# The first two weight pairs of an input projection taken in turns by quarters of k, and three gate steps one chunk later

### What does this kernel compute?

```python
h = rmsnorm(h_res, pre_mix_g[l])
q_da, k_da, v_da, q_g, k_g, v_g, g_g, lr_g = split_cols(h @ w_in[l])
...
o_da = diff_attention(q_da, k_da, v_da, lam, da_subln_g[l], lam_init)
o_gla = gla(q_g, k_g, v_g, g_g, lr_g, gla_gate_w2[l], gla_gate_b[l], gla_norm_g[l])
y = jnp.concatenate([o_da, o_gla], axis=-1) @ w_out[l]
h_res = h_res + rmsnorm(y, post_mix_g[l])
h = rmsnorm(h_res, pre_ffn_g[l])
y = conv_ffn(h, w_up[l], conv_w[l], conv_b[l], w_down[l])
h_res = h_res + rmsnorm(y, post_ffn_g[l])
```

### What was edited?

Slots 0 to 7 take the chunks in the order pair 0 quarter 0, pair 1 quarter 0, pair 0 quarter 1, and so on; the loads of the weights and of x, and the splits of the tiles of x, follow that order. Pair 0 is evacuated in slot 6 after seven used chunks instead of in slot 5 after four. Tiles 12 to 15 of x are split in slot 1, and the squares of x and their sums move two slots on. Abs and Exp of the gates move from slot 10 to slot 11, Ln from 11 to 12, and VectorE's step that uses it from 12 to 13.

```diff
+    def part_of(c):
+        return (c % 2, c // 2) if c < 8 else (c // 4, c % 4)
...
-            for n in range(1, len(XT_PARTS)):
-                k0, k1 = XT_PARTS[n]
-                sp.dma_start(xT[:, k0:k1, :], features[:, k0:k1, :]).then_inc(xT_landed[n], 16)
-                if n > 1:
-                    load_chunk(sp, w_in_v[:, 4 * (n - 1):4 * n, 0:2 * P], 0, n - 1, True)
-            for c in range(4, IN1):
-                col = pairs[c // 4][0]
-                load_chunk(sp, w_in_v[:, 4 * (c % 4):4 * (c % 4) + 4, col:col + 2 * P], c // RAW, c % RAW, c < RAW)
+            for c in range(IN1):
+                p, quarter = part_of(c)
+                col = pairs[p][0]
+                if c % 2 == 0 and c < 8:
+                    k0, k1 = XT_PARTS[1 + quarter]
+                    sp.dma_start(xT[:, k0:k1, :], features[:, k0:k1, :]).then_inc(xT_landed[1 + quarter], 16)
+                if c > 0:
+                    load_chunk(sp, w_in_v[:, 4 * quarter:4 * quarter + 4, col:col + 2 * P], c // RAW, c % RAW, c < RAW)
...
-            for k in range(KT):
+            def x_hi(k):
                 if k in PART_OF:
                     act_e.wait_ge(xT_landed[PART_OF[k]], 16)
-                if k % 4 == 0 and k > 0:
-                    split_hi(act_e, 0, k // 4, first=True)
                 act_e.activation(a_hi[:, k, :], xT[:, k, :], ACT.Copy, scale=par_col(G_PRE + k)).then_inc(x_hi_ready, 1)
+
+            for k in range(8):
+                if k == 4:
+                    split_hi(act_e, 0, 1, first=True)
+                x_hi(k)
                 if k < 2:
                     first_half_hi(k)
+            for c in (2, 3):
+                split_hi(act_e, 0, c, first=True)
+            for k in range(8, 12):
+                x_hi(k)
...
-                if slot < 4:
-                    x_square(slot)
+                if slot == 1:
+                    for k in range(12, KT):
+                        x_hi(k)
+                if 2 <= slot < 6:
+                    x_square(slot - 2)
...
                     act_e.wait_ge(par_ready, 1)
-
+                if slot == LR_SLOT + 2:
                     for hd in range(n_gla):
                         await_evacuated(act_e, ("gates", hd))
                     link(act_e.activation(az_all, z_all, ACT.Abs))
                     link(act_e.activation(az_all, az_all, ACT.Exp, scale=-1.0))
-                if slot == LR_SLOT + 2:
+                if slot == LR_SLOT + 3:
                     act_e.activation(az_all, az_all, ACT.Ln, bias=1.0).then_inc(soft_ready, 1)
...
-            for k in range(KT):
-                if k % 4 == (2 if k < 4 else 0):
+            for k in range(8):
+                if k in (2, 4):
                     split_lo(dve, 0, k // 4)
+                x_lo(k)
+            for c in (2, 3):
+                split_lo(dve, 0, c)
+            for k in range(8, 12):
                 x_lo(k)
...
+            def evacuate_pair(p, used):
+                _, t0, kind = pairs[p]
+                a = Q0 if kind == "q" else 0
+                dve.wait_ge(chunk_used, used)
+                for m in range(2):
+                    dst, src = tile(t0 + m)[:, a:n_tok], psum[:, 2 * (p % 2) + m, 0:n_tok - a]
+                    if p < 2:
+                        dve.tensor_copy(dst, src).then_inc(tiles_evacuated, 1)
+                    else:
+                        dve.tensor_tensor(dst, src, rb[:, a:n_tok], ALU.mult).then_inc(tiles_evacuated, 1)
...
                 ahead = slot + STREAM_LEAD
+                if slot == 6:
+                    evacuate_pair(0, 7)
                 if lo_on_vector(ahead) or ahead < FIRST_LO:
                     split_lo(dve, ahead // RAW, ahead % RAW)
-                if 2 <= slot < 5:
-                    dve.wait_ge(ss_ready, slot)
-                    link(dve.tensor_tensor(x_sq_groups[:, 0], x_sq_groups[:, 0], x_sq_groups[:, slot - 1], ALU.add))
-                if slot == 4:
+                if slot == 1:
+                    for k in range(12, KT):
+                        x_lo(k)
+                if 4 <= slot < 7:
+                    dve.wait_ge(ss_ready, slot - 2)
+                    link(dve.tensor_tensor(x_sq_groups[:, 0], x_sq_groups[:, 0], x_sq_groups[:, slot - 3], ALU.add))
+                if slot == 6:
...
-                if slot == 5 or slot % 4 == 3 and slot > 3:
...
+                if slot % 4 == 3 and slot > 3:
+                    evacuate_pair(slot // 4, slot + 1)
...
-                if slot == LR_SLOT + 3:
+                if slot == LR_SLOT + 4:
 
                     dve.wait_ge(soft_ready, 1)
                     link(dve.scalar_tensor_tensor(out=z_all, in0=z_all, scalar=0.0, in1=az_all, op0=ALU.min,
...
             for slot in range(IN1):
-                p, kind = slot // 4, pairs[slot // 4][2]
+                p, quarter = part_of(slot)
+                kind = pairs[p][2]
...
-                if slot < 6:
-                    early_chunk(slot, 2 * p, t0)
+                if slot < 8:
+                    early_chunk(slot, quarter, 2 * p, t0)
```

More of the change, by code:

```diff
@@ L1608, in _, with early_chunk @@
             busy(3, N_WARM)
-            def early_chunk(j, bank, t0):
+            def early_chunk(j, quarter, bank, t0):
                 for step, (w, a) in enumerate(((w_hi, a_hi), (w_lo, a_hi), (w_hi, a_lo))):
@@ L1615, in early_chunk @@
                     for kk in range(4):
-                        k = 4 * (j % 4) + kk
+                        k = 4 * quarter + kk
                         if step == 0:
```

### What did one profiled run look like?

How to read it: one execution, slowest core, us unless ns; L and a number is a source line. 1 busy time by engine, 2 the same in 40 slices (tenths; PEclk the granted TensorE clock), 3 DMA queues, 4 the chain that set the end, 5 groups by cost and what they waited for, 6 DMA issues and landing times.

```text
span 1231.8 us, 23737 instructions
## 1 busy us (share of the span) xinstructions
PE 1209.4 (98%) x8954; PEld 1149.2 (93%) x8954; DVE 670.0 (54%) x958; ACT 603.0 (49%) x908; POOL 481.1 (39%) x222
## 2 busy tenths in 40 slices
PE   9989999999999999999999999999999999999997
PEld 8989999999999998999999999999999988888885
DVE  7664545554565338666666666666566652322324
ACT  7444545445655436644544544544544544444444
POOL 0133333332334433344444444444444444444443
PEclk9989999999999999999999999999999999999999
DMA  9635454544445564466556556556556565556651
GB/s 330 194 105 170 138 167 142 155 121 128 141 147 176 179 190 135 144 195 187 175 180 187 177 178 187 178 177 187 180 176 187 173 200 200 191 187 202 188 170 69
DMA packets 175695, 212.31 MB, mean 172 GB/s; under 512 B 6688, under 2 KB 162720, under 8 KB 175520
## 3 DMA queue, kind: packets, MB, share of 16 engines
q1 hardware_dynamic: 175216, 210.32, 55.3%
q10 hardware_dynamic: 432, 1.34, 0.3%
HBM read 209.53 MB, written 2.10 MB: 172 GB/s over the span
## 4 chain that ended last, share of the span: by engine, by line
PE 91%; DVE 5%; ACT 2%; DMA 1%; issue 1%; SPq 0%; DVEq 0%; ACTq 0%
PE psum L414 67%; PE psum L1755 18%; PE psum L1401 1%; DVE w_lo L398 1%; DMA raw<-in_w_in 1%; DVE a_lo L1234 1%; DVE a_lo L944 1%; ACT w_hi L394 1%; PE psum L1456 1%; PE psum L1566 1%; PE psum L1783 0%; PE psum L1482 0%; DVE temp L1050 0%; PE psum L1584 0%; DVE xT L1250 0%
## 5 line engine op out<-in xcount | busy, mean ns | idle before, releaser
L398 POOL TENSOR_TENSOR w_lo<-raw,w_hi 128x1024 fp32r<-128x1024 f32 x190 | 466.5, 2455 | 729.0 <-ACT w_hi L394 729.0
L414 PE MATMUL psum<-a_hi,w_hi 128*128 128x258 f32 (+1 forms) x2360 | 676.4, 287 | 4.2 <-DVE w_lo L398 1.4
L414 PE MATMUL psum<-a_lo,w_hi 128*128 128x258 f32 (+1 forms) x2360 | 674.8, 286 | 0.0
L414 PE MATMUL psum<-a_hi,w_lo 128*128 128x258 f32 (+1 forms) x2360 | 671.1, 284 | 0.0
L394 ACT ACTIVATE w_hi<-raw 128x1024 fp32r<-128x1024 f32 x391 | 411.6, 1059 | 476.2 <-PE psum L414 347.2
L398 DVE TENSOR_TENSOR w_lo<-raw,w_hi 128x1024 fp32r<-128x1024 f32 x202 | 266.7, 1321 | 419.7 <-ACT w_hi L394 418.6
L414 PEld LDWEIGHTS psum<-a_hi,w_hi 128*128 128x128 f32 x2360 | 449.3, 190 | 10.8 <-issue 5.5
L414 PEld LDWEIGHTS psum<-a_lo,w_hi 128*128 128x128 f32 x2360 | 449.5, 190 | 0.0
L414 PEld LDWEIGHTS psum<-a_hi,w_lo 128*128 128x128 f32 x2360 | 447.1, 189 | 0.1
L1292 DVE SCALAR_TENSOR_TENSOR proj<-proj,par 128x256 f32<-128x256 f32 x88 | 112.8, 1282 | 40.7 <-ACT proj L810 40.7
L1755 PE MATMUL psum<-w_hi,a_lo 128*128 128x512 f32 x336 | 130.7, 389 | 0.0
(11 more groups left out here) (232 smaller groups left out, 621.0 us busy)
## 6 DMA issues: line engine op xcount, KB each, us to landing
raw<-in_w_up SPq DMA_DIRECT2D x176, 512.0 KB, 3.6
raw<-in_w_in SPq DMA_DIRECT2D x95, 512.0 KB, 4.3
raw<-in_w_down SPq DMA_DIRECT2D x88, 512.0 KB, 4.0
raw<-in_w_out SPq DMA_DIRECT2D x32, 512.0 KB, 3.7
xT<-in_features SPq DMA_DIRECT2D x3, 544.0 KB, 7.8
temp<-in_post_ffn_g ACTq DMA_DIRECT2D x1, 1024.0 KB, 7.4
out<-proj SPq DMA_DIRECT2D x2, 512.0 KB, 2.7
out<-proj SPq DMA_DIRECT2D x4, 256.0 KB, 2.8
```

The costliest lines, as they stand in the source:

```text
L398: eng.tensor_tensor(w_lo[:, j % SPLIT, :], raw[:, j, :], w_hi[:, j % SPLIT, :], ALU.subtract)\
L414: mm = pe.matmul(psum[:, bank + m, 0:t1 - t0], w[:, j % SPLIT, cols], a[:, k, t0:t1], start=(k == 0 and step == 0), stop=(k == KT - 1 and ...
```

### How fast was the old version?

| | before |
|---|---|
| median of 3 runs | 1233.22 us (1232.12 to 1233.62) |
| profiled execution, time / span | 1233.57 us / 1231.8 us |
| TensorE busy | 1209.4 us (98%) |
| VectorE, ScalarE, GpSimd busy | 670.0 (54%), 603.0 (49%), 481.1 us (39%) |
| mean granted TensorE clock | 0.996 |
| TensorE's first matmul of the projection | 6.45 us |
| slot 12's first matmul | 50.20 us |
| ScalarE: Abs, Exp, split of chunk 15, Ln, split of chunk 16 | from 49.98, 51.13, 52.28, 53.25, 54.25 us |
| ScalarE's Ln of the gates (line 651) | 1.10 us |
| VectorE: split of chunk 16, line 1011 (gates), mask (line 1027) | from 55.33, 56.81, 58.12 us |
| VectorE's step of the gates (line 1011) | 1.28 us |
| VectorE idle for ScalarE's exponentials (line 1044) | 1.91 us |
| GpSimd: splits of chunks 17 and 19 | 63.18 us, 4.72 us for both |

### What was predicted before the run?

TensorE, busy 98% of the span, was taken to bound the kernel. Savings of 1.3 + 4.0 + 2.8 = 8.1 us, a little taken off for a colliding second piece, gave 1225.8 us, range 1223.8 to 1229.6.

### What happened to the run time?

The edit hardly moved the run time (-0.34%).

| | before | after |
|---|---|---|
| median | 1233.07 us (1231.89 to 1233.62, 8 runs) | 1228.88 us (1227.50 to 1229.31, 8 runs) |
| profiled execution, time / span | 1233.57 / 1231.8 us | 1228.22 / 1226.5 us |
| TensorE busy | 1209.4 us | 1206.4 us |
| mean granted clock | 0.996 | 0.998 |

The ratio after to before is 0.9966, 95% interval 0.9957 to 0.9975: faster by 4.2 us, with an interval of about 3.1 to 5.3 us. The two profiled executions lie 5.3 us apart, a little more than the medians.

The account below looks back on a forecast made before the run.

Parts of the forecast that it names:

- The sum of 8.1 us: Total expected saving: 1.3 us at the start, 4.0 us of the late gap, 2.8 us of slow clock.
- a second piece that still collides: Line 1050's second piece still running beside a GpSimd split; a little was taken off the 8.1 us for it.
- The late gap: TensorE's 4.90 us wait ahead of the first head's transposed probabilities: chain 2.3 us shorter, second piece 1.7 us, 0.9 left.
- The clock behind it: 72 matmuls and five transposes after the long gap, at granted clock 0.50: some 2.8 us come back.
- The start: TensorE's waits for second-quarter x tiles (0.54 us) and pair 0's evacuation at slot 8 (0.74 us) both close: 1.3 us.
- a collision that the change takes apart: Line 1050's two pieces beside two GpSimd splits, 4.86 us; second piece should fall between them, saving some 1.7 us.
- The way to slower: First 30 us: ScalarE and VectorE fall behind, new gap over 3.5 us halves clock, late gap stays: about 1236.5 us.

Follow-up runs that it names:

- the turns alone: The changed kernel with the three gate steps put back, leaving pairs 0 and 1 in turns: 1232.76 us, ratio 0.9998 to the kernel before.

### Why was the prediction right in direction and range, and its sum too large?

The main cause of the measured gain is the move of the gates' Ln and of VectorE's step after it behind the work that the first head waits for. With these steps (and Abs and Exp) moved alone, the kernel took 1227.61 us against 1233.29 us, and with the turns alone 1232.76 us (ratio 0.9998, 0.9989 to 1.0008). The three gate steps were moved together in these runs; what each is worth is read from the traces and not tested. Forecast were 1225.8 us with a range of 1223.8 to 1229.6; 1228.88 us was measured. The sum of 8.1 us came out as 4.2 us in the medians and 5.3 us between the profiles. The direction rests on a mechanism that held. That the range held is in part luck: its slow end was left open for a second piece that still collides, and what filled it were the start and a collision that the forecast didn't have.

- **The late gap.** Forecast: of the 4.90 us that TensorE waited for the first head's probabilities, 4.0 go, by a chain 2.3 us shorter and by the second piece of VectorE's multiply-add falling between two GpSimd splits. The mechanism held, and the whole gap is gone, but not by the forecast's terms alone. The two pieces took 2.80 us in place of 4.86 us, beside one split in place of two: 2.1 us. They began only 1.65 us sooner, counted from the first matmul of slot 12 (50.76 to 62.25 us, before 50.20 to 63.34 us). The rest of the gap was closed by TensorE coming 1.68 us later, because of the new gap below. With that new gap taken out, the pieces began 2.2 us sooner on the same count, and 0.7 us of the late gap was left where the forecast had 0.9 us.
- **The clock behind it.** Forecast: 2.8 us come back. Held: five transposes and 72 matmuls took 12.44 us at a granted clock of 0.50 for most of it, and 9.63 us after. That this was 1.2 GHz against 2.4 GHz is what the Trainium skill, "TensorE: Matmul & The Clock Gate", section "What's actually happening", says of its two levels, and the trace agrees: the windows of 1 us within the slow stretch read 0.50.
- **The start: the step that failed.** Forecast: the gaps of 0.54 and 0.74 us both close, 1.3 us. The first closed. The second grew to 1.48 us, and one of 0.28 us came up behind it, so the term of 1.3 us came out as a loss of 0.5 us (0.54 less 0.74 and 0.28). The reasoning looked at when pair 0's sums are complete and not at when VectorE is free to evacuate them. By the new load order three more weight chunks lie ahead of the last tiles of x; ScalarE waited 2.92 us for these tiles, and its squares and VectorE's sums moved behind them. Slot 8 began at 33.57 us before and after. In three profiles of kernels with this opening ScalarE began on these tiles at 20.88, 21.61 and 20.16 us, VectorE began to evacuate pair 0 11.9 us later each time, and TensorE's gap at slot 8 was 1.48, 2.64 and 1.04 us: the landing sets the start, and the work behind it on ScalarE and VectorE is longer than what TensorE has left to do. With the evacuation alone put ahead of this stretch, the gap at slot 8 vanished and 2.25 us stood ahead of the sum of squares; with the tiles of x alone loaded sooner, the wait for them became one of 2.89 us for a weight chunk. With two squares and one sum put into the idle time, the 11.9 us became 11.1 us, and 1.08 us of the gap were left. The turns brought TensorE to slot 8 sooner (31.74 us in place of 32.83 us with the turns alone) and had it wait there.
- **A gap that the forecast hadn't.** Moving Abs and Exp one chunk later puts ScalarE's split of chunk 15 ahead of them, so GpSimd starts its part of that chunk at 52.18 us and no longer at 53.42 us. There it meets VectorE's rescaling, which took 3.66 us in place of 1.46 us, and the first scores wait 1.68 us. With the rescaling put two slots sooner it took 1.46 us, and that wait was gone; 0.7 us came back at the probabilities. So the forecast counted a collision that the change takes apart, and not the one that it makes.
- **The way to slower** was a start that falls behind TensorE by over 3.5 us and halves the clock, with the late gap staying. The start did fall behind, by 1.0 to 2.6 us, and the late gap closed. But the clock didn't need 3.5 us: with gaps of 2.21 us (the tiles of x loaded sooner) and 2.25 us (the evacuation sooner), at slot 8 and behind its first chunk, it fell to 0.50.

In the balance of the profiles, 4.90 and 0.54 us of gaps and 2.8 us of clock are gone; new are 1.68, 0.74 (1.48 less 0.74) and 0.28 us, and 0.41 us ahead of the first matmul. That makes 5.1 us, against 5.3 us between the spans. The forecast took the other engines to keep ahead of TensorE from about 85 us on. TensorE is idle for 5.9 us between 300 and 600 us, but by the same amount before and after, so this cost the forecast nothing. The 0.41 us are of one execution: the first matmul began at 7.21 us there, and at 6.60 us with the evacuation put sooner, whose opening is the same. The medians lie 1.1 us closer than the profiles do. In the profiled execution after, the clock stayed at 1.00 through the new gaps; six of the eight executions had a mean granted clock of 0.997 where the profiled one had 0.998, which fits a short slow stretch in them. But they left no trace, and where such a stretch would lie is open, so this part is argued and not shown.

### What carries over to other kernels?

When one engine's step is moved, follow what starts earlier because of it: an engine that is off the critical path (here GpSimd) can begin beside a step that is on it, and more than double that step (1.46 to 3.66 us here). When an accumulation is completed sooner, the gain counts only from when the engine that must drain it is free; add up that engine's work over the stretch before counting it. A change of two independent parts is worth timing in parts: here one carried the gain, and the other alone made no difference that could be measured (ratio 0.9989 to 1.0008). Where a change moves a wait by a microsecond or so, take the same wait from more than one execution first: the same program had 1.04 and 2.64 us at one place.

### What did the runs show of the hardware?

VectorE operations with two tensors in SBUF stood still for as long as a GpSimd split (2.38 us alone) ran beside them. A product of 128 x 128 elements took 0.28 us in the kernel before, and 2.47 us in the changed one, where it began 0.06 us after a split; a piece of the rescaling, 128 x 258 or 272, took 2.63 us in place of 0.43 us. An operation with one of its inputs in PSUM (line 992 of the kernel before, 128 x 272) took 0.44 us in the middle of a split, and 0.43 us in the changed kernel with no split beside it. The Trainium skill, "SBUF — State Buffer", section "SBUF: two separate sides", calls the port pair that VectorE and GpSimd share an exclusive lock, "not a bandwidth split", which an operation of VectorE with two SBUF inputs also takes. The durations agree with it: both operations lost 2.2 us, about the rest of the split's time, whatever their own length.

The granted clock fell after shorter gaps than the 4.90 us one, and not each time. In the profile of the kernel with the tiles of x loaded sooner, it was below 1.00 from 34 to 38 us, after a gap of 2.21 us (windows: the granted clock is third from last).

```profile
33.00:34.00 1.00, 0.43 (x3) 0.43 (x4) 1.00 (x3) 0.00 (x0) 0.00 (x0) 1.00 1.09 347
34.00:35.00 1.00, 1.00 (x8) 1.00 (x7) 1.00 (x2) 0.00 (x0) 0.00 (x0) 0.67 1.11 350
35.00:36.00 1.00, 1.00 (x6) 1.00 (x6) 0.96 (x2) 0.00 (x0) 0.00 (x0) 0.50 1.10 348
36.00:37.00 1.00, 1.00 (x7) 1.00 (x6) 0.97 (x2) 0.00 (x0) 0.00 (x0) 0.50 1.10 348
37.00:38.00 1.00, 1.00 (x7) 1.00 (x7) 1.00 (x2) 0.00 (x0) 0.00 (x0) 0.62 1.10 346
```

With the turns alone a gap of 2.64 us at the same place left the clock at 1.00. The gap of 1.68 us ahead of the scores left it at 1.00 in the profiles of the change and of the gates' steps alone (1.67 us there), and brought it to 0.50 for about 3 us in those of three other kernels that share it. So a gap of under 2 us has a price that is paid in some executions. In each of these slow stretches the windows fall short of the full clock by 1.7 us in all (0.33, 0.50, 0.50 and 0.38 us in the ones shown), which is an estimate of that price. A gap isn't needed either: in the kernel with the rescaling moved, the clock fell the same way from 242 to 246 us, though TensorE's timeline has no idle time in the 17 us before. It ran small matmuls there, of 16 partitions, among the large ones.

```profile
241.00:242.00 1.00, 1.00 (x7) 0.63 (x6) 0.00 (x0) 0.00 (x0) 1.00 (x1) 1.00 0.69 242
242.00:243.00 1.00, 1.00 (x7) 0.99 (x7) 0.84 (x2) 0.00 (x0) 1.00 (x1) 0.72 0.00 0
243.00:244.00 1.00, 1.00 (x6) 1.00 (x6) 0.93 (x3) 0.00 (x0) 0.10 (x1) 0.50 0.00 0
```

The spread between executions of one kernel followed the mean granted clock in some kernels: with the tiles of x loaded sooner, 1227.49 us at 0.998 and 1231.79 us at 0.994, and the trace of the latter has three such stretches (from 34, 58 and 457 us). It did not in the kernel with the rescaling moved, with 1226.81 us at 0.996 and 1228.74 us at 0.997.
